# Two tiles scaled on GpSimd by the seed of a norm, one tile's squares summed there, the spatial weights turned on VectorE, and the mixer's sums a quarter later

## The chip, the core and the metric

The kernel runs on one core of a Trainium2 chip. The metric is the device time of one execution in microseconds (us); the numbers given are medians of several runs. The five engines of the core have queues of their own and meet through semaphores: TensorE (PE in the profile, with its weight loads as PEld), VectorE (DVE), ScalarE (ACT), GpSimd (POOL) and SyncE (SP), which issues the DMA of the weights.

## The reference

The program is one inference step of a trunk of two layers, each with a sequence mixer and a channel mixer. 256 positions of a prompt and 8 single positions of other sequences, 264 columns in all, share the weights. Cut to what matters here:

```
def rmsnorm(x, g):
    return x * rsqrt(mean(x * x) + EPS) * g
for i in range(2):
    h  = rmsnorm(x, g_mix_pre[i])
    op = even(h) if i == 0 else cmlp(h)          # i == 0: window attention beside a gated convolution
    x  = x + rmsnorm(op, g_mix_post[i])
    h  = rmsnorm(x, g_ffn_pre[i])
    a  = relu(h @ w_ffn_up[i])
    x  = x + rmsnorm((a * a) @ w_ffn_down[i], g_ffn_post[i])

def cmlp(h):
    u, v = split(gelu(h @ w_in))
    v    = layernorm(v, ln_g, ln_b)              # mean, centring, mean of squares, rsqrt, scale
    mix  = tril(w_s) @ v + b_s                   # 16 groups, chunks of 128 positions
    return (u * mix) @ w_out
```

D_MODEL is 2048 and FFN_W 8192. Everything is float32.

## The kernel before

The residual x lies in SBUF as 16 tiles of 128 channels by 264 columns (T), in 8 pairs (PAIRS); y, of the same shape, holds the output of a sublayer. Every product is made of float32 numbers split into two parts of fewer bits, hi and lo: hi by hi, lo by hi, hi by lo (L1615, L1616, L1617). The weights come in blocks of 256 columns; a block is worked in four quarters (NQ) of four k-tiles each (QK), 24 matmuls a quarter. SyncE loads a quarter into `raw`, ScalarE rounds it to `whi` (L648), VectorE makes `wlo` = raw - whi (L1073, and L1081 for the wave below; `next_lo` in the code), for a block to come, quarter by quarter, so that both engines run beside TensorE all the time. `take_block` and `take_tail` bring a finished block from PSUM to y.

Between two sublayers stands a norm seam, numbered k: k=0 behind the even mixer, k=1 behind the first FFN, k=2 behind the spatial mixer (cmlp); k=3 is the end. GpSimd sums the squares of y pair by pair into `acc_post` (L532, L535), folds its two halves (L525) and multiplies y by the norm's gain (`gain`, L547; the last pair, TAIL, by itself). The last block is not in that sum: its two tiles of squares are `sq_tail`, made by ScalarE (L671 and L673; at k=1 L676 and L678). TensorE adds over channels by matmuls with a constant matrix: `statistic`, L1687 with `acc_post` and L1691 with `sq_tail`. ScalarE takes the inverse root, a rough seed `tmp` (L631; at k=1 L637, of a variance that VectorE forms first, L1094). VectorE improves it to `rs_post` by L1102 and L1103 and a last step L1104, and makes y*rs (L1143) and x + y (L1144) for tiles 0 and 1 one by one, then for pairs (L1132, L1137). ScalarE rounds the new normed x to `hhi` (L690), VectorE makes `hlo` (L1108).

TensorE does not wait for all of it: in `wave` it runs some matmuls whose result is thrown away (`warm`, L1645; 16, 10 and 22 at k=0, 1, 2), and then takes two blocks at once, k-tile pair by k-tile pair (L1660, L1661, L1671), 24 matmuls a pair, as the pairs of x come in. The second pair waits for the second `hhi`.

In cmlp the gelu of the second half is v. Its sum over channels is asked for by TensorE after the first quarter (b, q) = (0, 0) of the first block behind it (ST_MEAN, an L1687 with `acc_post`, the fold being GpSimd's L525); VectorE copies it (L1563) and subtracts it from y's pairs, two in each quarter of that block (L1566); ScalarE squares them, GpSimd adds the squares (L535, `acc_pre`), and TensorE asks for their sum after quarter (1, 3) of the next block (ST_LN). The mixer's input has one more such sum, ST_PRE2, asked for after quarter (0, 3) of its first whole block. The spatial weights `w_s` are turned by TensorE in the seam k=1 (`turn_ws`, 32 matmul passes, L1921) and copied by ScalarE. At the end the squares are summed by position instead (`token_statistic`, L1698, matmuls of one column).

## Time and profile before

| | us |
|---|---|
| median of 3 runs | 2172.39 (2170.96 to 2174.66) |
| the profiled execution | 2173.65 |
| its span, from the first to the last instruction | 2171.9 |
| TensorE busy | 2139.7 (99% of the span, 17667 matmuls) |
| VectorE busy | 1284.2 (59%) |
| ScalarE busy | 984.7 (45%) |
| GpSimd busy | 211.0 (10%) |
| mean granted clock of TensorE | 0.997 of full speed |

Busy time is counted by engine and overlaps between engines. The profiled execution's time is 1.75 us over its span: what lies before the first and behind the last instruction.

### The profile page before, as it was taken

The page shows a single profiled execution, that of the slowest core. Times are in us where ns is not written, and L with a number is a line of the kernel's source. Part 1 is how long each engine was busy: PE and PEld are TensorE (multiplying, and loading weights), DVE is VectorE, ACT ScalarE, POOL GpSimd, SP SyncE. Part 2 cuts the span into 40 slices and gives each one's busy share as a digit, 9 for nine tenths or more (in the row PEclk, how much of TensorE's full clock was granted, in tenths as well). Part 3 has the DMA queues.
Part 4 walks back from the last instruction along what each step waited for, and adds up shares of the span by engine and source line. Part 5 has one row for each costly group of instructions (what it writes and reads, how often), then busy time and mean ns, then how long its engine had stood idle before and what let it go on. Part 6 is the DMA issues. An engine that isn't in the chain of part 4 may idle for free.

```text
span 2171.9 us, 42899 instructions
## 1 busy us (share of the span) xinstructions
PE 2139.7 (99%) x17667; PEld 2122.5 (98%) x17667; DVE 1284.2 (59%) x1453; ACT 984.7 (45%) x1229; POOL 211.0 (10%) x162
## 2 busy tenths in 40 slices
PE   7999999999999999999999999999999999999998
PEld 6999999999999999999999999999999999999998
DVE  6566757654554455455576675575455545546777
ACT  5544545443443344344455564444344434434443
POOL 3001212000000000011223201200000000000111
PEclk9999999999999999999999999999999999999999
DMA  7753455555555665565546555655555556556552
GB/s 223 231 190 129 156 174 175 173 176 186 182 180 187 196 187 177 182 186 176 189 141 210 161 172 176 193 155 176 188 179 180 187 177 186 178 183 185 175 182 90
DMA packets 380792, 386.99 MB, mean 178 GB/s; under 512 B 6820, under 2 KB 378588, under 8 KB 380574
## 3 DMA queue, kind: packets, MB, share of 16 engines
q1 hardware_dynamic: 374610, 379.96, 56.6%
q10 hardware_dynamic: 6100, 5.87, 0.8%
q8 instruction: 60, 0.98, 0.2%
q14 instruction: 22, 0.18, 0.0%
HBM read 380.10 MB, written 5.71 MB: 178 GB/s over the span
## 4 chain that ended last, share of the span: by engine, by line
PE 93%; DVE 4%; POOL 1%; ACT 1%; issue 0%; DMA 0%; DVEq 0%; SPq 0%; POOLq 0%; ACTq 0%
PE ps L1615 30%; PE ps L1617 29%; PE ps L1616 29%; DVE hlo L1108 1%; PE ps L1660 1%; PE ps L1661 1%; PE ps L1671 1%; DVE wlo L1073 1%; POOL acc_pre L535 1%; DVE region L1360 0%; PE ps L2017 0%; ACT whi L648 0%; DVE xlo L1081 0%; PE ps L1863 0%; PE ps L1849 0%
## 5 line engine op out<-in xcount | busy, mean ns | idle before, releaser
L1073 DVE TENSOR_TENSOR wlo<-raw,whi 128x1024 fp32r<-128x1024 f32 x688 | 867.6, 1266 | 717.4 <-ACT whi L648 716.2
L648 ACT ACTIVATE whi<-raw 128x1024 fp32r<-128x1024 f32 x688 | 727.5, 1060 | 1014.8 <-PE ps L1617 1011.1
L1615 PE MATMUL ps<-hhi,whi 128*128 128x264 f32 x2944 | 842.6, 286 | 6.9 <-DVE hlo L1108 4.2
L1616 PE MATMUL ps<-hlo,whi 128*128 128x264 f32 x2944 | 835.1, 284 | 0.0
L1617 PE MATMUL ps<-hhi,wlo 128*128 128x264 f32 x2944 | 835.0, 284 | 0.0
L1615 PE MATMUL ps<-ahi,whi 128*128 128x264 f32 x2528 | 717.2, 284 | 0.4 <-DVE wlo L1073 0.4
L1616 PE MATMUL ps<-alo,whi 128*128 128x264 f32 x2528 | 715.4, 283 | 0.0
L1617 PE MATMUL ps<-ahi,wlo 128*128 128x264 f32 x2528 | 715.4, 283 | 0.0
L1615 PEld LDWEIGHTS ps<-hhi,whi 128*128 128x128 f32 x2944 | 555.5, 189 | 13.2 <-issue 6.5
L1617 PEld LDWEIGHTS ps<-hhi,wlo 128*128 128x128 f32 x2944 | 555.3, 189 | 0.0
L1616 PEld LDWEIGHTS ps<-hlo,whi 128*128 128x128 f32 x2944 | 555.1, 189 | 0.1
L1615 PEld LDWEIGHTS ps<-ahi,whi 128*128 128x128 f32 x2528 | 475.3, 188 | 1.1 <-DVE wlo L1073 0.6
L1617 PEld LDWEIGHTS ps<-ahi,wlo 128*128 128x128 f32 x2528 | 475.3, 188 | 0.0
L1616 PEld LDWEIGHTS ps<-alo,whi 128*128 128x128 f32 x2528 | 474.9, 188 | 0.0
L532 POOL COPY acc_pre<-sq 128x528 f32<-128x528 f32 x5 | 5.1, 1013 | 761.7 <-ACT sq L915 716.4
L535 POOL TENSOR_TENSOR acc_pre<-acc_pre,sq 128x528 f32<-128x528 f32 x35 | 52.2, 1490 | 155.6 <-ACT sq L915 140.3
L1326 DVE TENSOR_TENSOR y<-y,ps 128x528 f32 (+1 forms) x62 | 43.7, 704 | 39.2 <-PE ps L1617 39.1
L1411 DVE TENSOR_SCALAR region<-ps 128x528 f32<-128x528 f32 x64 | 45.3, 708 | 34.7 <-PE ps L1617 33.7
L535 POOL TENSOR_TENSOR acc_post<-acc_post,sq 128x528 f32<-128x528 f32 x24 | 40.6, 1692 | 213.5 <-ACT sq L682 213.5
L690 ACT ACTIVATE hhi<-x,gains 128x264 fp32r<-128x264 f32 x64 | 29.8, 508 | 42.7 <-DVE x L1137 33.4
L1415 DVE TENSOR_TENSOR alo<-region,ahi 128x528 f32 (+1 forms) x64 | 45.3, 708 | 5.0 <-ACT ahi L897 5.0
L896 ACT ACTIVATE region<-region 128x528 f32<-128x528 f32 x64 | 40.4, 632 | 9.2 <-DVE region L1411 9.2
(243 smaller groups left out, 1080.3 us busy)
## 6 DMA issues: line engine op xcount, KB each, us to landing
raw<-in_w_ffn_up_dram SPq DMA_DIRECT2D x128, 1024.0 KB, 5.6
raw<-in_w_ffn_down_dram SPq DMA_DIRECT2D x128, 1024.0 KB, 5.3
raw<-in_w_in_even_dram SPq DMA_DIRECT2D x36, 1024.0 KB, 5.1
raw<-in_w_in_cmlp_dram SPq DMA_DIRECT2D x32, 1024.0 KB, 5.5
raw<-in_w_out_even_dram SPq DMA_DIRECT2D x16, 1024.0 KB, 5.3
raw<-in_w_out_cmlp_dram SPq DMA_DIRECT2D x16, 1024.0 KB, 5.2
region<-in_x_prompt_dram SPq DMA_DIRECT2D x4, 512.0 KB, 7.9
out_y_prompt_dram<-region SPq DMA_DIRECT2D x7, 256.0 KB
```

The costliest lines, as they stand in the source:

```text
L535: pool.tensor_tensor(acc[:, :, :], acc[:, :, :], sq[:, s % 2], ALU.add).then_inc(sq_used, 1)
L648: act.activation(whi[:, QK * q:QK * q + QK, :], raw[:, 2 * par + q // 2, k, :], ACT.Copy).then_inc(w_hi_ready, 1)
L690: ins = act.activation(hhi[:, t, :], x[:, t, :], ACT.Copy, scale=gains[:, G_PRE[k], t:t + 1])
L896: act.activation(asq[:, :, :], relu[:, :, :], ACT.Square).then_inc(asq_ready, 1)
L1073: dve.tensor_tensor(wlo[:, QK * q:QK * q + QK, :], raw[:, 2 * par + q // 2, k, :], whi[:, QK * q:QK * q + QK, :].bitcast(F32), ALU.subtrac ...
L1108: ins = dve.scalar_tensor_tensor(out=hlo[:, t, :], in0=x[:, t, :], scalar=gains[:, G_PRE[k], t:t + 1], in1=hhi[:, t, :].bitcast(F32), op0= ...
L1326: dve.tensor_tensor(dst, dst, pair(par), ALU.add).then_inc(taken, 1)
L1411: dve.tensor_scalar(relu[:, :, :], pair(par), 0.0, None, ALU.max).then_inc(taken, 1)
L1415: dve.tensor_tensor(alo[:, bass.ds(4 * i + 2 * par, 2), :], asq[:, :, :], ahi[:, bass.ds(4 * i + 2 * par, 2), :].bitcast(F32), ALU.subtrac ...
L1615: pe.matmul(out, whi[:, k, cols], hi[:, k, ::-1], start=(k == 0), stop=False)
L1616: pe.matmul(out, whi[:, k, cols], lo[:, k, ::-1], start=False, stop=False)
L1617: mm = pe.matmul(out, wlo[:, k, cols], hi[:, k, ::-1], start=False, stop=(k == CH - 1))
```

## The change

- GpSimd adds the first tile of `sq_tail` to `acc_post`, which TensorE summed by itself; only then is `sums_ready` given. At k = 0, 1 and 2 GpSimd then waits for ScalarE's root and multiplies y's tiles 0 and 1 by the seed. The gain of the last pair stands behind that.
- VectorE makes the last Newton step and the product with y in one instruction for these two tiles (L1162 of the changed kernel); the step that forms `rs_post` for the other tiles follows behind the second of them (L1165).
- VectorE turns the spatial weights by 32x32 blocks in the last eight up blocks of the first FFN, two instructions to a block. TensorE's turns and ScalarE's two copies go; one matmul remains in the seam.
- `warm` becomes 13, 18 and 22. Small moves in the seams: ScalarE's table load stands ahead of the last early wave weights, and VectorE takes the tail at k=1 ahead of a wave wlo.
- ST_PRE2 is asked for after quarter (1, 0), ST_MEAN after (0, 1). The centring stands in quarters (0, 1) to (1, 0), the squares in (0, 2) to (1, 1). ST_LN stays after (1, 3).
- At the end six matmuls of `token_statistic` move from before the last quarter into those behind it.

```diff
@@ class constants
+        ROOT_POST = {0: 2, 1: 3, 2: 6}
+        CENTRE_AT = {(0, 1): (0, 1), (0, 2): (2, 3), (0, 3): (4, 5), (1, 0): (6, 7)}
+        SQUARE_AT = {(0, 2): (0, 1), (0, 3): (2, 3), (1, 0): (4, 5), (1, 1): (6, 7)}
@@ GpSimd, residual(k)
                 sum_squares(acc_post, MIX_POST[k][0], TAIL, gain)
+                pool.wait_ge(tail_ready, 2 * k + 1)
+                pool.tensor_tensor(acc_post[:, 0, :], acc_post[:, 0, :], sq_tail[:, 0, :], ALU.add
+                                   ).then_inc(sums_ready, 1)
+                if k in ROOT_POST:
+                    pool.wait_ge(gained, PAIRS * k + 1)
+                    pool.wait_ge(root_ready, ROOT_POST[k])
+                    for t in range(2):
+                        pool.tensor_tensor(y[:, t, :], y[:, t, :], tmp[:, :], ALU.mult).then_inc(seeded, 1)
                 pool.wait_ge(tail_ready, 2 * k + 2)
                 pool.wait_ge(taken, AFTER[k])
                 gain(TAIL)
@@ ScalarE
                     for t in WAVE_EARLY:
+                        if t == WAVE_EARLY[-1]:
+                            act.activation(small[:, 41:42], eps_col, ACT.Abs_reciprocal_sqrt)
                         wave_hi(n // 2 + 1, k, t)
-                    act.activation(small[:, 41:42], eps_col, ACT.Abs_reciprocal_sqrt)
...
-                    if b == 0:
-                        for c in (2 * q, 2 * q + 1):
+                    if (b, q) in SQUARE_AT:
+                        for c in SQUARE_AT[b, q]:
                             act.wait_ge(centred, c + 1)
@@ VectorE, norm_residual
                 for t in range(2):
-                    step(dve.tensor_tensor(y[:, t, :], y[:, t, :], rs_post[:, :], ALU.mult))
+                    dve.wait_ge(seeded, 2 * k + t + 1)
+                    step(dve.scalar_tensor_tensor(out=y[:, t, :], in0=rs_post[:, :], scalar=1.5, in1=y[:, t, :],
+                                                  op0=ALU.add, op1=ALU.mult))
                     dve.tensor_tensor(x[:, t, :], x[:, t, :], y[:, t, :], ALU.add).then_inc(x_added_v, 1)
+                dve.scalar_tensor_tensor(out=rs_post[:, :], in0=rs_post[:, :], scalar=1.5, in1=tmp[:, :], op0=ALU.add,
+                                         op1=ALU.mult).then_inc(post_ready, 1)
+                dve.wait_ge(post_ready, k + 1)
@@ VectorE, the last eight up blocks of the first FFN
+            def turn_ws(b):
+                for q_in in (2 * (b % 2), 2 * (b % 2) + 1):
+                    ins = turn_sub(ws_flat, ws_raw, b // 2, q_in, 0, CH, SUB * (b // 2))
+                if b == UNIT - 1:
+                    ins.then_inc(ws_ready, 1)
@@ VectorE, the spatial mixer
-                    if b == 0:
-                        if q == 0:
+                    if (b, q) in CENTRE_AT:
+                        if CENTRE_AT[b, q][0] == 0:
                             dve.wait_ge(stat_ready, ST_MEAN + 1)
                             step(dve.tensor_copy(rs_post[:, :], ps_stat))
-                        for c in (2 * q, 2 * q + 1):
+                        for c in CENTRE_AT[b, q]:
@@ TensorE, statistic
-                    for j in range(2):
-                        pe.wait_ge(tail_ready, 2 * k + j + 1)
-                        mm = pe.matmul(ps_stat, mean_w[:, :], sq_tail[:, j, :], start=False, stop=(j == 1))
+                    pe.wait_ge(tail_ready, 2 * k + 2)
+                    mm = pe.matmul(ps_stat, mean_w[:, :], sq_tail[:, 1, :], start=False, stop=True)
@@ TensorE, the mixer
-                    if (par, q) == (0, 3):
+                    if (par, q) == (1, 0):
                         pe.wait_ge(sums_ready, ST_PRE2 + 1)
                         statistic(acc_pre)
...
-                    if (b, q) == (0, 0):
+                    if (b, q) == (0, 1):
                         pe.wait_ge(sums_ready, ST_MEAN + 1)
                         statistic(acc_post)
```

How instructions stand now is seen on two engines. First GpSimd, in the seam k=0: the last of its squares, the fold and the gains, before:

```order
L535 TENSOR_TENSOR acc_post<-acc_post,sq 128x528
L525 TENSOR_TENSOR acc_post<-acc_post 128x264
L547 TENSOR_TENSOR y<-y,gains 128x528 x2
L558 MEMSET y 128x4224
```

and with the change:

```order
L541 TENSOR_TENSOR acc_post<-acc_post,sq 128x528
L531 TENSOR_TENSOR acc_post<-acc_post 128x264
L556 TENSOR_TENSOR y<-y,gains 128x528
L561 TENSOR_TENSOR acc_post<-acc_post,sq_tail 128x264
L567 TENSOR_TENSOR y<-y,tmp 128x264 x2
L556 TENSOR_TENSOR y<-y,gains 128x528
L575 MEMSET y 128x4224
```

The sum of a tail tile (L561) and the two products with the seed (L567) have come between the last two gains.

On VectorE, in the same seam, from the first Newton step to the second pair's sum into x, before:

```order
L1102 SCALAR_TENSOR_TENSOR rs_post<-tmp 128x264
L1103 SCALAR_TENSOR_TENSOR rs_post<-ps,rs_post 128x264
L1104 SCALAR_TENSOR_TENSOR rs_post<-rs_post,tmp 128x264
L1143 TENSOR_TENSOR y<-y,rs_post 128x264
L1144 TENSOR_TENSOR x<-x,y 128x264
L1143 TENSOR_TENSOR y<-y,rs_post 128x264
L1144 TENSOR_TENSOR x<-x,y 128x264
L1108 SCALAR_TENSOR_TENSOR hlo<-x,gains,hhi 128x264
L1132 TENSOR_TENSOR y<-y,rs_post 128x528
L1108 SCALAR_TENSOR_TENSOR hlo<-x,gains,hhi 128x264
L1137 TENSOR_TENSOR x<-x,y 128x528
```

and with the change:

```order
L1114 SCALAR_TENSOR_TENSOR rs_post<-tmp 128x264
L1115 SCALAR_TENSOR_TENSOR rs_post<-ps,rs_post 128x264
L1162 SCALAR_TENSOR_TENSOR y<-rs_post,y 128x264
L1164 TENSOR_TENSOR x<-x,y 128x264
L1162 SCALAR_TENSOR_TENSOR y<-rs_post,y 128x264
L1164 TENSOR_TENSOR x<-x,y 128x264
L1165 SCALAR_TENSOR_TENSOR rs_post<-rs_post,tmp 128x264
L1119 SCALAR_TENSOR_TENSOR hlo<-x,gains,hhi 128x264
L1150 TENSOR_TENSOR y<-y,rs_post 128x528
L1119 SCALAR_TENSOR_TENSOR hlo<-x,gains,hhi 128x264
L1155 TENSOR_TENSOR x<-x,y 128x528
```

The last Newton step has moved from the third place to the seventh; there are eleven instructions in both.

VectorE again, in the layer norm, from the wlo of the first quarter on (L1563 copies the mean, L1566 centres a pair), before:

```order
L1073 TENSOR_TENSOR wlo<-raw,whi 128x4x256
L1563 COPY rs_post<-ps 128x264
L1566 TENSOR_TENSOR y<-y,rs_post 128x528 x2
L1073 TENSOR_TENSOR wlo<-raw,whi 128x4x256
L1566 TENSOR_TENSOR y<-y,rs_post 128x528 x2
```

and with the change:

```order
L1080 TENSOR_TENSOR wlo<-raw,whi 128x4x256 x2
L1598 COPY rs_post<-ps 128x264
L1601 TENSOR_TENSOR y<-y,rs_post 128x528 x2
L1080 TENSOR_TENSOR wlo<-raw,whi 128x4x256
L1601 TENSOR_TENSOR y<-y,rs_post 128x528 x2
```

One more wlo stands ahead of the copy.

## Rows read from the trace of the kernel before

**Rows 1.** Page, part 1: busy us (share of the span) xinstructions
```profile
PE 2139.7 (99%) x17667; PEld 2122.5 (98%) x17667; DVE 1284.2 (59%) x1453; ACT 984.7 (45%) x1229; POOL 211.0 (10%) x162
```

**Rows 2.** Waits of TensorE: engine, line, releaser; us in total, times, longest
```profile
PE ps L1687 <- POOL acc_pre L525: 3.1, 2, 1.6
PE ps L1691 <- ACT sq_tail L676: 0.6, 1, 0.6
```

**Rows 3.** Timeline of TensorE, first seam: start us, us, instruction, count, idle before
```profile
363.01 0.61 PE L1687 MATMUL ps<-acc_post,mean_w 128*128 128x264 f32 x2
363.45 1.05 PE L1691 MATMUL ps<-sq_tail,mean_w 128*128 128x264 f32 x4
...
371.30 0.39 PE L1660 MATMUL ps<-hhi,xhi 128*128 128x264 f32 x1
```

**Rows 4.** Timelines of VectorE, ScalarE and GpSimd, first seam
```profile
359.88 3.48 DVE L1081 TENSOR_TENSOR wlo<-raw,whi 128x1024 fp32r<-128x1024 f32 x3
364.54 0.48 ACT L631 ACTIVATE tmp<-ps,small 128x264 f32<-128x264 f32 x1 [0.94 <-PE ps L1691]
365.06 0.51 DVE L1102 SCALAR_TENSOR_TENSOR rs_post<-tmp 128x264 f32<-128x264 f32 x1 [0.99 <-ACT tmp L631]
...
369.59 0.70 DVE L1137 TENSOR_TENSOR x<-x,y 128x528 f32<-128x528 f32 x1
364.21 1.07 POOL L547 TENSOR_TENSOR y<-y,gains 128x528 f32<-128x528 f32 x1 [5.33 <-DVE y L1344]
```

**Rows 5.** Timelines of GpSimd, VectorE and TensorE, second seam
```profile
1109.58 1.07 POOL L547 TENSOR_TENSOR y<-y,gains 128x528 f32<-128x528 f32 x1 [5.70 <-ACT sq_tail L678]
1110.41 0.43 DVE L1094 SCALAR_TENSOR_TENSOR var<-rs_pre,ps 128x264 f32<-128x264 f32 x1 [1.36 <-PE ps L1691]
1115.02 0.28 PE L1660 MATMUL ps<-hhi,xhi 128*128 128x264 f32 x1
...
1117.93 0.28 PE L1660 MATMUL ps<-hhi,xhi 128*128 128x264 f32 x1
```

**Rows 6.** Timelines in the layer norm, and the lines view of wlo
```profile
1215.08 0.71 PE L1687 MATMUL ps<-acc_post,mean_w 128*128 128x264 f32 x2 [1.51 <-POOL acc_post L525]
1237.50 0.71 PE L1687 MATMUL ps<-acc_pre,mean_w 128*128 128x264 f32 x2 [1.51 <-POOL acc_pre L525]
1216.49 1.33 DVE L1566 TENSOR_TENSOR y<-y,rs_post 128x528 f32<-128x528 f32 x2
1224.01 2.33 DVE L1073 TENSOR_TENSOR wlo<-raw,whi 128x1024 fp32r<-128x1024 f32 x1 [1.66 <-ACT whi L648]
1231.51 1.31 DVE L1566 TENSOR_TENSOR y<-y,rs_post 128x528 f32<-128x528 f32 x2
1214.29 0.74 POOL L525 TENSOR_TENSOR acc_post<-acc_post 128x264 f32<-128x264 f32 x1
1222.49 2.77 POOL L535 TENSOR_TENSOR acc_pre<-acc_pre,sq 128x528 f32<-128x528 f32 x2 [2.46 <-ACT sq L1007]
L1073 DVE TENSOR_TENSOR wlo<-raw,whi x688: 1210/1226/2408, 15.0 to 2148.1; 128x1024 fp32r<-128x1024 f32 x172
```

**Rows 7.** TensorE's timeline; windows, busy by engine, then the granted clock, DMA share, GB/s
```profile
170.69 4.29 PE L1815 MATMUL ps<-region 128*128 128x8 f32 x32
...
174.84 0.57 PE L1615 MATMUL ps<-hhi,whi 128*128 128x264 f32 x1
173.50:180.30 6.80, 6.80 (x33) 6.80 (x33) 0.80 (x2) 1.03 (x5) 1.93 (x2) 0.50 0.55 178
1235.00:1239.00 4.00, 2.49 (x19) 2.21 (x18) 3.98 (x3) 3.98 (x4) 2.37 (x2) 1.00 0.40 140
```

**Rows 8.** Window in the first FFN (PE, PEld, DVE, ACT, POOL); timeline, last FFN
```profile
400.00:520.00 120.00, 120.00 (x1001) 120.00 (x1000) 63.75 (x60) 50.71 (x55) 0.00 (x0) 1.00 0.61 191
1986.52 2.84 DVE L1360 STREAM_TRANSPOSE region<-x 32x512 f32<-32x512 f32 x4
```

**Rows 9.** Timeline of TensorE at the end of the last FFN
```profile
2154.98 0.72 PE L1698 MATMUL ps<-mean_w,acc_post 128*128 128x1 f32 x6
```

More of the change, by code:

```diff
@@ L188, in build @@
         ws_t = part(4224, CH, P)
+        ws_flat = part(4224, CH * P)
         b_bc = part(4224 + 2048, CH, P)
@@ L537, in sum_squares @@
                         pool.wait_ge(sq_used, s + 1)
-                        fold(acc)
+                        if after:
+                            step(fold(acc))
+                        else:
+                            fold(acc).then_inc(sums_ready, 1)
                     if after:
@@ L612, in _ @@
             pool.wait_ge(v_summed, PAIRS)
-            fold(acc_post)
+            fold(acc_post).then_inc(sums_ready, 1)
             sum_squares(acc_pre, SQ_LN)
@@ L1100, in newton, with steps_to @@
             def newton(out, mean, eps, seed):
+                steps_to(out, mean, eps, seed)
+                return dve.scalar_tensor_tensor(out=out, in0=out, scalar=1.5, in1=seed, op0=ALU.add, op1=ALU.mult)
+            def steps_to(out, mean, eps, seed):
                 dve.wait_ge(root_ready, roots[0])
@@ L1103, in newton @@
                 step(dve.scalar_tensor_tensor(out=out, in0=mean, scalar=eps, in1=out, op0=ALU.add, op1=ALU.mult))
-                return dve.scalar_tensor_tensor(out=out, in0=out, scalar=1.5, in1=seed, op0=ALU.add, op1=ALU.mult)
             def lo_tile(k, t):
@@ L1353, in product_before_norm @@
                 take_block(P0 + UNIT // 2 - 1, 0, UNIT - 2, add)
-                for t in WAVE_EARLY:
+                for t in WAVE_EARLY[:-1]:
                     wave_lo(P0 + UNIT // 2, k, t)
+                if not add:
+                    wave_lo(P0 + UNIT // 2, k, WAVE_EARLY[-1])
                 take_tail(n0 + UNIT - 1, k, add)
+                if add:
+                    wave_lo(P0 + UNIT // 2, k, WAVE_EARLY[-1])
             def turn_sub(dst, src, q_out, q_in, k0, count, tok0):
@@ L1404, in last_product @@
                 turn_y_samples(2)
-                dve.wait_ge(stat_ready, ST_POST3 + 1)
-                step(dve.scalar_tensor_tensor(out=sum_tok, in0=pre_tok, scalar=EPS, in1=ps[:, 7, 3:6], op0=ALU.mult,
-                                              op1=ALU.add))
                 take_tail(N_END - 1, 3, True)
@@ L1447, in last_up_blocks @@
                     relu_lo(m0 + b, b // 2, par)
-                    if b == 0:
-                        wait_added(dve, 2, 0)
-                        wait_added(dve, 2, PAIRS - 1)
-                    turn_x_prompt(b)
-                turn_x_samples()
+                    if last:
+                        if b == 0:
+                            wait_added(dve, 2, 0)
+                            wait_added(dve, 2, PAIRS - 1)
+                        turn_x_prompt(b)
+                    else:
+                        if b == 0:
+                            dve.wait_ge(ws_masked, 1)
+                        turn_ws(b)
+                if last:
+                    turn_x_samples()
             def ffn(l, n0, last):
@@ L1578, in _ @@
             ffn(1, N_FFN[1], True)
+            dve.wait_ge(stat_ready, ST_POST3 + 1)
+            step(dve.scalar_tensor_tensor(out=sum_tok, in0=pre_tok, scalar=EPS, in1=ps[:, 0, 0:3], op0=ALU.mult,
+                                          op1=ALU.add))
             dve.wait_ge(stat_ready, ST_POST3 + 2)
-            step(dve.tensor_tensor(sum_tok, sum_tok, ps[:, 0, 0:3], ALU.add))
-            dve.wait_ge(stat_ready, ST_POST3 + 3)
             dve.tensor_tensor(var_tok, sum_tok, ps[:, 7, 6:9], ALU.add).then_inc(var_ready, 1)
@@ L1911, in _ @@
             mm.then_inc(z_turned, 1)
-            def turn_ws(r):
-                if r == 0:
-                    pe.wait_ge(ws_masked, 1)
-                    pe.wait_ge(z_out, 1)
-                else:
-                    pe.wait_ge(ws_ready, r)
-                for g in range(8):
-                    mm = pe.transpose(ps_s[:, g // 4, P * (g % 4):P * (g % 4) + P], ws_raw[:, 8 * r + g, :],
-                                      ident[:, :])
-                if r:
-                    mm = pe.matmul(ps[:, 6, 0:CH], mean_w[0:1, :], ws_raw[0:1, :, 0], start=True, stop=True)
-                mm.then_inc(ws_turned, 1)
             def ffn(l, n0):
@@ L1949, in ffn @@
                     post_statistic(1)
-                    turn_ws(0)
-                    turn_ws(1)
+                    pe.wait_ge(ws_masked, 1)
+                    pe.matmul(ps[:, 6, 0:CH], mean_w[0:1, :], ws_raw[0:1, :, 0], start=True, stop=True
+                              ).then_inc(ws_turned, 1)
                 else:
@@ L1969, in last_blocks @@
                 turn_y(*Y_TURNS[0])
-                pe.wait_ge(tail_ready, 7)
+                pe.wait_ge(sums_ready, ST_POST3 + 1)
                 pe.wait_ge(taken, N_END - 1)
-                token_statistic((sq_tail[:, 0, :],), ps[:, 0, 0:3])
+                token_statistic((acc_post[:, 0, :],), ps[:, 0, 0:3])
                 pe.wait_ge(tail_ready, 8)
@@ L1988, in _ @@
             ffn(0, N_FFN[0])
-            wave(N_CIN, hhi, hlo, 2, 10)
+            wave(N_CIN, hhi, hlo, 2, 18)
             for par in range(2):
```

57 lines of the change are left out of this document (25 added, 32 removed).

## The prediction

> **What bounds the kernel now.** The page's first part says it at once: TensorE is busy 99% of the span [rows 1], so time can be lost or won only where it waits, and the share column cannot say where that is. The waits of TensorE by releaser come next [rows 2]. Two lines touch the change: GpSimd's sum `acc_pre` (3.1 us in two waits, the longer 1.6) and 0.6 us for a square of the tail; the wait for `acc_post`, once 1.51 us, stands in the timeline of the layer norm [rows 6]. The reader is to see that each is short and that they lie in the norm seams and in the mixer. The timelines of TensorE [rows 3] and of the three engines that feed it [rows 4] in the seam behind the even mixer give the order there: statistic, ScalarE's root, VectorE's two Newton steps and a third, the product, the sum into x, ScalarE's hhi, and only then may TensorE go on. The second pair of normed tiles is started at 371.30 [rows 3], just after VectorE's sum of x ends at 369.59 + 0.70 = 370.29 and ScalarE has rounded its two tiles [rows 4]: the chain of the *second* pair sets the end there, not that of the first, which the change shortens.
>
> **GpSimd and VectorE exclude each other.** At the same place VectorE's L1102 takes 0.51 us [rows 4], where an instruction of that size takes 0.43 [rows 5]. GpSimd's L547 runs from 364.21 to 365.28; 365.28 - 0.13 + 0.43 = 365.58, which is where L1102 ends (365.57); the 0.13 is read from this pair. In the mixer one of 688 wlo, whose median is 1226 ns, takes 2.33 us from 1224.01; GpSimd's adds end at 1222.49 + 2.77 = 1225.26, and 1225.26 - 0.13 + 1.23 = 1226.36 against the observed 1226.34 [rows 6]. So an instruction of one engine that comes while the other holds the operands' port waits to its end, less 0.13 us, and then takes its own time. VectorE's L1094, which has one operand in PSUM, took 0.43 us in the middle of a GpSimd product [rows 5]: with a PSUM operand there is no such wait. The change sets three GpSimd instructions with two SBUF operands right into VectorE's chain; I cost it by this rule.
>
> **Seams after the even mixer and after the spatial mixer (k=0 and 2).** Removed: one TensorE pair of `sq_tail`, 363.45 - 363.01 = 0.44 us [rows 3]. Added: GpSimd's sum of that tile, with the duration of the fold of the same size, 0.74 us at 1214.29 [rows 6] (0.75 below, rounded up). The tile is ready while VectorE's three wlo run to 359.88 + 3.48 = 363.36 [rows 4], so the sum ends at 363.36 - 0.13 + 0.75 = 363.98 and the statistic starts at about 364.03 instead of 363.01: 1.02 - 0.44 = 0.58 us later. If GpSimd came ahead of the last wlo the seam would gain 0.24.
> Count now from the root's end R (364.54 + 0.48). Before, the second pair's sum into x ends at R + 5.27. After, first Newton step R + 0.04 to 0.47; GpSimd's first seed product waits for it and ends at 0.47 - 0.13 + 0.75 = R + 1.09; the second Newton step reads PSUM and is not delayed; the second seed product is issued at R + 1.04, ahead of VectorE's first fused product, and ends at R + 1.79; the fused product ends at 1.79 - 0.13 + 0.43 = R + 2.09; GpSimd's gain of the last pair, which ran ahead of the root before (364.21 [rows 4]) and now stands behind the seeds, waits for it and ends at 2.09 - 0.13 + 1.07 = R + 3.03; the sum into x then ends at R + 3.33, against R + 2.41 before. From there VectorE has the same instructions as before and the third Newton step besides (0.46): the second pair's sum ends 1.38 later. Together 0.58 + 1.38 = **+2.0 us for each of the two seams**. Without collisions the seeds would give nothing here, since VectorE has as many instructions up to the second pair as before (the third step moved, it did not vanish); so the bounds are -0.24 and +2.0, and I take the upper, which is what the rows' rule gives.
> The Trainium skill (GPSIMD Engine Reference, section 3.1) gives a two-operand GpSimd sum about 2.6 cycles an element at 1.2 GHz; for 264 elements an estimate by that page is 0.57 us, the row says 0.74. By the page each seam would be shorter by some 0.4 us; the row decides.
>
> **Seam before the spatial mixer (k=1).** The 0.6 us wait for the tail's square [rows 2] goes for the most part, as VectorE takes the tail ahead of a wlo: root 0.35 earlier (an estimate, that wait less the extra hop). Here the variance lies in SBUF, so every Newton step collides, and GpSimd comes first (its wait on the root is the shorter by some hundredths): seed, step, seed, step, gain, product, sum alternate, and by the same arithmetic x's first tile is 1.3 later and, with the moved step, the second pair 1.75. That makes 1.75 - 0.35 = 1.4. TensorE started pair 0 at 1115.02 and pair 1 2.91 us later [rows 5], which is its own work for a pair (2.92 us), with a few tenths to spare. **+1.2 us**; bounds -0.7 (no collision; the transposes that held the start are gone) and +1.4. The 32 transposes and the two copies stood in this seam alone; beside the chain they are worth what the -0.7 holds.
>
> **VectorE turns the spatial weights.** Sixteen instructions of 32x512, 0.71 us each (2.84 for four), two in each of eight blocks of the first FFN. In that stretch TensorE runs a matmul in 120.00/1001 = 0.12 us, so a block of 96 takes 11.5 us, and VectorE is busy 63.75 of 120 us: 6.1 us a block, 7.5 with the turns [rows 8]; the four at 1986.52 stand in one such block of the last FFN. **0**; upper bound 0.7, one of them ahead of one late wlo.
>
> **The mixer's first sum, a quarter later.** `acc_pre`'s wait of 1.6 us in rows 2 goes, since a quarter of TensorE's work, 24 matmuls of 0.12 us [rows 8] or 2.89 us, is put ahead of it. The next quarter still needs its wlo: **-1.5 us** (bounds -1.6 and -0.5).
>
> **The layer norm's two sums.** The mean's wait of 1.51 us [rows 6] goes in the same way. But the centring starts from that sum: before, at 1216.49, or 2.9 us after the first quarter ended (1215.08 - 1.51 = 1213.57). After, the sum stands behind the second quarter, VectorE makes that quarter's wlo first, and the centring starts 5.7 us after that same end. From centring's start to the squares' sum the loop is bound by the shared port: four periods of (1231.51 - 1216.49)/3 = 5.0 us [rows 6], in each two centrings of 0.67, a wlo of 1.22 and two GpSimd adds of 1.3 (2.77 for two, one blocked start in it), which is more than a quarter of TensorE. Before, the sum was ready at 1237.50, 23.9 after 1213.57; after, 5.7 + 21.0 = 26.7, less about half a microsecond as the last squares have no wlo beside them: 26.1. The place where TensorE asks for it did not move in the program, and it arrives there 1.51 earlier, at 20.8 instead of 22.3. So TensorE waits 26.1 - 20.8 = 5.3 us where it waited 1.51 [rows 6]: net 5.3 - 1.5 - 1.5 = **+2.2 us** (bounds -3.0, where the port does not bind and both waits go, and +2.8).
>
> **The clock after that wait.** The granted clock was 0.50 from 173.50 to 180.30; what TensorE did before it fell were 32 tiny matmuls of 4.29 us; full quarters began again at 174.84 [rows 7]. Over 5.46 us of full matmuls half speed costs 2.7 us. Behind the 1.51 us wait of the layer norm the clock stayed at 1.00 [rows 7]. A wait of 5.3 us is longer than the tiny matmuls: **+2.7 us** (bounds 0 and 3.4, half of the 6.8 us).
> The Trainium skill (TensorE: Matmul & The Clock Gate, section HAM oscillation) says that idle gaps between stretches of matmuls, too, bring the clock down; no row of this kernel shows it, since its gaps are short. By the page the sum is +8.1, without it +5.4.
>
> **The end.** The six token matmuls at 2154.98 (0.72 us with the last one's run-out, which overlaps what follows [rows 9]) leave the path: **-0.55**, bounds -0.7 and 0.
>
> Sum: 2.0 + 2.0 + 1.2 - 1.5 + 2.2 + 2.7 - 0.55 = +8.05 us. On the profiled execution of 2173.65 us (span 2171.9, 1.75 around it) that is 2181.7; that execution lies 1.26 over the median of the three runs, 2172.4, so the median becomes **2180.4**.
>
> **Rivals.** First, on the other side: *the port does not bind*. If GpSimd's short instructions find it free, the seams give -0.24, -0.24 and -0.7, the mixer -1.5 and -3.0, the end -0.55: -6.2, or 2166.1 us. For it speaks that VectorE is idle 41% of the time; against it the blocked instructions of rows 4 and 6, in the very stretches. It decides where the squares' sum is ready within 20.8 us of the first quarter's end. Second, *half of it binds*: GpSimd's tail sum comes ahead of the last wlo (-0.8 a seam), the layer norm waits some 3 us and the clock holds: +1 to +4, about 2175. For it: the tile and the last wlo come within a few tenths of each other. Third, *all waits as forecast, but the clock holds*: +5.4, 2177.8. Fourth, *the clock also falls at the seams*, where TensorE's waits grow by about 2 us: 3.4 more for one, 2187 to 2191 for one to three of them; against it the warm matmuls that fill these seams.
>
> **Numbers.** The forecast 0.42, the first rival 0.18, the second 0.17, the third 0.18, the fourth 0.05. About 0.2%, or 4.3 us, is what a measurement of this kernel can tell from no change: below 2168.1 lies the first rival (0.18), between that and 2176.7 the second and a little of the first (0.18 in all), above it the rest (0.64). The likeliest case by itself spans 2177 to 2184. The range goes from 2167 to 2186: most of the first rival's upper half is in, the fourth is out.
>
> **What would show it.** In the profile after: a wait of TensorE for `acc_pre` at the layer norm's squares of about 5 us, with a slice of granted clock under 1.00 behind it (a wait under 2 us refutes the step). GpSimd's L567 at over 0.9 us and VectorE's L1162 and L1164 above 0.43 at k=0, 1 and 2; all at their own durations would refute the port's rule. The second pair of each seam 1 to 2 us later after `last_quarter` than before. No wait for `acc_pre` at the mixer's first sum and none for `acc_post`. Wrong would be the whole if the layer norm's wait were gone: then the sum turns negative.

## The result, and the profile after

Six runs of the changed kernel have a median of 2180.39 us (2179.05 to 2183.08), six of the kernel before 2171.89 us (2170.96 to 2174.66): ratio 1.0038, 95% interval [1.0028, 1.0047]. The change costs 8.5 us; 8.05 were forecast. On another chip, run once more, it was 2180.47 against 2172.15 us. The profiled execution took 2179.66 us, span 2177.9.

The page's first part and the waits of TensorE by releaser answer to [rows 1, 2]:

```profile
PE 2138.7 (98%) x17644; PEld 2120.8 (97%) x17644; DVE 1301.9 (60%) x1468; ACT 983.2 (45%) x1227; POOL 228.4 (10%) x172
PE ps L1696 <- ACT hhi L707: 7.2, 6, 2.5
PE ps L1723 <- POOL acc_pre L531: 5.2, 1, 5.2
...
PE ps L1723 <- POOL acc_post L561: 2.5, 3, 0.9
```

TensorE's busy time is nearly the same as before, and it waits more. The wait for `acc_pre` that stood twice with 1.5 us each is now one of 5.2, that for `acc_post` has moved from the layer norm into the seams (three of up to 0.9, on GpSimd's new sum L561), and the normed tile is waited for six times, 7.2 us in all, where it was 1.8 in two.

The seam behind the even mixer, timelines of the four engines, to be laid beside [rows 3, 4]:

```profile
363.24 0.68 PE L1723 MATMUL ps<-acc_post,mean_w 128*128 128x264 f32 x2 [0.94 <-POOL acc_post L561]
...
368.88 0.36 PE L1696 MATMUL ps<-hhi,xhi 128*128 128x264 f32 x1 [2.06 <-ACT hhi L707]
...
372.52 0.39 PE L1696 MATMUL ps<-hhi,xhi 128*128 128x264 f32 x1 [0.27 <-ACT hhi L707]
364.41 0.48 ACT L648 ACTIVATE tmp<-ps,small 128x264 f32<-128x264 f32 x1 [1.68 <-PE ps L1726]
359.02 3.48 DVE L1088 TENSOR_TENSOR wlo<-raw,whi 128x1024 fp32r<-128x1024 f32 x3
...
366.10 0.87 DVE L1162 SCALAR_TENSOR_TENSOR y<-rs_post,y 128x264 f32<-128x264 f32 x1 [0.27 <-POOL y L567]
367.00 1.18 DVE L1164 TENSOR_TENSOR x<-x,y 128x264 f32<-128x264 f32 x1
...
370.80 0.70 DVE L1155 TENSOR_TENSOR x<-x,y 128x528 f32<-128x528 f32 x1
361.36 1.74 POOL L561 TENSOR_TENSOR acc_post<-acc_post,sq_tail 128x264 f32<-128x264 f32 x1 [3.35 <-ACT sq_tail L688]
365.03 1.64 POOL L567 TENSOR_TENSOR y<-y,tmp 128x264 f32<-128x264 f32 x2 [1.93 <-ACT tmp L648]
366.64 1.25 POOL L556 TENSOR_TENSOR y<-y,gains 128x528 f32<-128x528 f32 x1
```

VectorE's fused product of tile 0 takes 0.87 us and its sum into x 1.18, where instructions of this size take 0.43; GpSimd's seed products and its gain stand in the same microseconds. The root ends at 364.41 + 0.48 = 364.89 = R. The forecast put the product's end at R + 2.09, the sum's at R + 3.33 and the second pair's sum at R + 6.65; they are at 366.97 = R + 2.08, 368.18 = R + 3.29 and 371.50 = R + 6.61. GpSimd's tail sum took 1.74 us because a wlo held the port: the three wlo (L1088) end at 362.50, and 362.50 - 0.13 + 0.74 = 363.11, where the sum ends at 363.10. TensorE waited 0.94 for it.

The layer norm, timelines and, below, windows with the granted clock, beside [rows 6, 7]:

```profile
1240.41 1.25 PE L1723 MATMUL ps<-acc_pre,mean_w 128*128 128x264 f32 x2 [5.18 <-POOL acc_pre L531]
1220.22 1.33 DVE L1601 TENSOR_TENSOR y<-y,rs_post 128x528 f32<-128x528 f32 x2
...
1231.71 3.57 DVE L1601 TENSOR_TENSOR y<-y,rs_post 128x528 f32<-128x528 f32 x2
1230.79 7.89 POOL L541 TENSOR_TENSOR acc_pre<-acc_pre,sq 128x528 f32<-128x528 f32 x4 [1.32 <-ACT sq L1014]
1217.80:1235.20 17.40, 17.40 (x145) 17.23 (x143) 16.08 (x14) 9.59 (x13) 10.58 (x7) 1.00 0.46 144
...
1235.00:1240.40 5.40, 0.24 (x2) 0.03 (x1) 5.40 (x5) 3.82 (x4) 5.14 (x3) 0.72 0.26 60
1240.40:1242.50 2.10, 2.08 (x7) 1.88 (x8) 1.40 (x2) 0.78 (x2) 0.00 (x0) 0.50 0.99 345
1242.50:1246.00 3.50, 3.50 (x25) 3.50 (x23) 1.01 (x3) 1.73 (x3) 0.00 (x0) 0.75 0.90 270
1246.00:1250.00 4.00, 4.00 (x36) 4.00 (x35) 1.82 (x3) 2.24 (x3) 0.00 (x0) 1.00 0.09 31
```

The centring starts at 1220.22, and a pair of centrings that took 1.31 to 1.33 us before takes up to 3.57, four adds of GpSimd 7.89: each waits for the other. TensorE asks for the sum at 1240.41 - 5.18 = 1235.23 and gets it 5.18 us later. The clock falls to 0.50 within that wait, not behind it: a mean of 0.72 over the 5.40 us to 1240.40 is 3.0 us of half clock. It stays at 0.50 to 1242.50, and a mean of 0.75 over the next 3.50 us is 1.75 us more: some 6.9 us in all, of which 3.85 lie behind the wait.

To see what each place cost, take one matmul behind each of them in both traces (starts in us) and the difference:

| matmul | before | after | difference | step |
|---|---|---|---|---|
| first of the blocks behind the attention | 181.90 | 181.04 | -0.86 | (see below) |
| second pair, seam k=0 | 371.30 | 372.52 | +1.22 | +2.08 |
| second pair, seam k=1 | 1117.93 | 1120.05 | +2.12 | +0.90 |
| second quarter behind the mixer's first sum | 1155.86 | 1156.90 | +1.04 | -1.08 |
| first behind the layer norm's squares | 1237.86 | 1241.09 | +3.23 | +2.19 |
| the same quarter, when the clock is back | 1239.61 | 1244.30 | +4.69 | +1.46 |
| second pair, seam k=2 | 1420.23 | 1426.97 | +6.74 | +2.05 |
| last of the last quarter | 2158.44 | 2164.50 | +6.06 | -0.68 |

The steps from the second on sum to +6.92: that is what the change costs between these two executions. The -0.86 ahead of it is 0.73 of later start and -1.59 of clock behind the attention, at a place that the change does not touch. There the kernel before has 6.8 us of half clock [rows 7]; the windows of the changed kernel have 3.4 (0.24 x 2 x 7.00, nearly all of it in the second):

```profile
168.00:176.00 8.00, 8.00 (x70) 8.00 (x70) 5.65 (x6) 4.19 (x11) 5.28 (x3) 0.99 0.42 134
176.00:183.00 7.00, 7.00 (x49) 6.71 (x49) 2.41 (x5) 2.32 (x4) 0.20 (x1) 0.76 0.45 148
```

The medians differ by 8.5 us, 2.5 more than the two profiled executions: that of the kernel before took 1.76 us more than its median, that of the changed kernel 0.73 less. The medians themselves lie between groups: of the changed kernel's six executions three took 2179.05 to 2179.66 us, two 2181.11 and 2181.25 and one 2183.08, and none took 2180.39. The 31 executions of the kernel before that ran beside the first four experiments stand in three groups, 2170.4 to 2171.1, 2172.0 to 2172.4 and 2173.5 to 2173.9 us, about 1.5 us apart.

### The profile page after: what moved, and what is told of

Read it like the earlier page. It is cut to its first block, busy times and chain, and to the rows that moved or that the text cites. A ratio compares the mean times of both kernels' runs of the same rounds, so it can differ in the third digit from the quotient of the medians.

```text
span 2177.9 us, 42819 instructions
## 1 busy us (share of the span) xinstructions
PE 2138.7 (98%) x17644; PEld 2120.8 (97%) x17644; DVE 1301.9 (60%) x1468; ACT 983.2 (45%) x1227; POOL 228.4 (10%) x172
## 4 chain that ended last, share of the span: by engine, by line
PE 93%; DVE 4%; POOL 1%; ACT 1%; issue 0%; DMA 0%; DVEq 0%; SPq 0%; POOLq 0%; ACTq 0%
PE ps L1651 30%; PE ps L1653 29%; PE ps L1652 29%; DVE hlo L1119 1%; POOL acc_pre L541 1%; PE ps L1696 1%; DVE wlo L1080 1%; PE ps L1697 1%; PE ps L1707 1%; DVE region L1387 0%; PE ps L2036 0%; DMA region<-in_x_sample_dram 0%; DVE xlo L1088 0%; PE ps L1898 0%; ACT hhi L707 0%
## 5 line engine op out<-in xcount | busy, mean ns | idle before, releaser
L541 POOL TENSOR_TENSOR acc_pre<-acc_pre,sq 128x528 f32<-128x528 f32 x35 | 58.5, 1671 | 147.4 <-ACT sq L921 137.9
```

Source lines behind the costliest of these rows:

```text
L541: pool.tensor_tensor(acc[:, :, :], acc[:, :, :], sq[:, s % 2], ALU.add).then_inc(sq_used, 1)
```

## The experiments

Each ran beside the kernel before on the same chip in five rounds; differences are of medians, against the kernel before of that call (2172.11 for the first four, 2172.25 for the next three, 2172.15 for the last two). The table behind the last experiment has the same differences read from the profiles.

**The seeds back on VectorE.** GpSimd's two products (L567) go, VectorE does as before:

```diff
-                if k in ROOT_POST:
-                    pool.wait_ge(gained, PAIRS * k + 1)
-                    pool.wait_ge(root_ready, ROOT_POST[k])
-                    for t in range(2):
-                        pool.tensor_tensor(y[:, t, :], y[:, t, :], tmp[:, :], ALU.mult).then_inc(seeded, 1)
...
-                    step(dve.scalar_tensor_tensor(out=y[:, t, :], in0=rs_post[:, :], scalar=1.5, in1=y[:, t, :],
-                                                  op0=ALU.add, op1=ALU.mult))
+                    step(dve.tensor_tensor(y[:, t, :], y[:, t, :], rs_post[:, :], ALU.mult))
...
```

> The changed kernel with the two products by the seed taken off GpSimd again: VectorE makes all three Newton steps and then the products, as before the change; the tail's sum on GpSimd, the later mixer sums and the rest stay. Theory (the seeds collide with VectorE on the port): each seam's second pair comes 1.2 to 1.4 us earlier, so about 4.0 us less than the changed kernel's +8.5 over the kernel before: +4.5 us (ratio 1.0020), and VectorE's product and sum of tile 0 at 0.43 us again. Rival one (the seams are late by the tail's sum alone, the seeds are hidden): +8.5 us. Rival two (the seeds shorten the chain, the rest costs more): over +9.5 us.

Measured 2174.65 us, +2.5, ratio 1.0013 [1.0004, 1.0022]: 5.7 us less than the changed kernel, more than the 4.0 expected. VectorE's timeline in the first seam:

```profile
367.29 0.43 DVE L1149 TENSOR_TENSOR y<-y,rs_post 128x264 f32<-128x264 f32 x1
367.76 0.43 DVE L1150 TENSOR_TENSOR x<-x,y 128x264 f32<-128x264 f32 x1
```

Both take 0.43 us again, and tile 0 is in x at 368.19, which is the root's end 365.84 + 2.35. In the profiles the steps of the three second pairs are 0.67, -0.69 and 0.60 here and 2.08, 0.90 and 2.05 in the changed kernel: 1.4, 1.6 and 1.45 us less, 4.45 together, a little over the 4.0 that the theory named. The whole of the profile is 4.6 us shorter; the other 1.1 show only in the medians. TensorE's waits for the first normed tile are 1.1, 1.3 and 0.9 us here and 2.1, 2.5 and 1.9 in the changed kernel.

**The mean in its first quarter.** The tables and the place of ST_MEAN as before the change:

```diff
-        CENTRE_AT = {(0, 1): (0, 1), (0, 2): (2, 3), (0, 3): (4, 5), (1, 0): (6, 7)}
-        SQUARE_AT = {(0, 2): (0, 1), (0, 3): (2, 3), (1, 0): (4, 5), (1, 1): (6, 7)}
+        CENTRE_AT = {(0, 0): (0, 1), (0, 1): (2, 3), (0, 2): (4, 5), (0, 3): (6, 7)}
+        SQUARE_AT = {(0, 0): (0, 1), (0, 1): (2, 3), (0, 2): (4, 5), (0, 3): (6, 7)}
...
-                    if (b, q) == (0, 1):
+                    if (b, q) == (0, 0):
                         pe.wait_ge(sums_ready, ST_MEAN + 1)
```

> The changed kernel with the layer norm's mean, centring and squares in the quarters that they had before the change. Theory (the later centring makes the wait at the squares' sum, and the wait makes the clock fall): the two waits of about 1.5 us come back, the one of 5.2 goes, and no half clock behind it: 2.2 us and 1.5 to 2.7 us of clock less than the changed kernel's +8.5: +3.6 to +4.8 us (ratio 1.0017 to 1.0022). Rival one (the wait costs but the clock is noise): +6.3 us. Rival two (the layer norm is even, all of the loss is in the seams): +8.5 us.

Measured 2176.95 us, +4.8, ratio 1.0020 [1.0011, 1.0029], at the upper end of the theory. The waits of TensorE:

```profile
PE ps L1723 <- POOL acc_post L531: 1.5, 1, 1.5
PE ps L1723 <- POOL acc_pre L531: 1.5, 1, 1.5
```

The one of 5.2 us is gone, and two of 1.5 are back. The move of the mean therefore cost 3.4 us against the changed kernel's own median, 3.7 by the differences to the kernel before, and 3.65 between the profiles.

**Thrown-away matmuls in the layer norm's wait.**

```diff
                     if (b, q) == (1, 3):
+                        pe.wait_ge(taken, n)
+                        for i in range(38):
+                            pe.matmul(ps[:, 2 * (1 - n % 2) + i % 2, 0:T][:, ::-1], hhi[:, i % QK, 0:P],
+                                      hhi[:, i % QK, ::-1], start=True, stop=True)
                         pe.wait_ge(sums_ready, ST_LN + 1)
```

> The changed kernel with 38 matmuls of thrown-away result (4.6 us of TensorE's work) put ahead of the wait for the layer norm's squares, so that the wait of 5.2 us is filled and not shortened. Theory (the idle wait makes the granted clock fall): clock 1.00 behind it, 1.5 to 2.7 us less than the changed kernel: +5.8 to +7.0 us over the kernel before (ratio 1.0027 to 1.0032). Rival one (the clock falls for another reason, or the fall costs nothing): +8.5 us with 0.50 in the windows behind the wait. Rival two (the dummies delay the statistic): over +8.5 us.

Measured 2178.26 us, +6.2, ratio 1.0027 [1.0017, 1.0037]: within the theory. Windows of its trace, the last three columns being granted clock, DMA share and GB/s:

```profile
368.80:372.09 3.29, 3.29 (x17) 3.29 (x16) 2.88 (x7) 1.15 (x3) 0.00 (x0) 0.50 0.04 13
1117.05:1119.69 2.64, 2.64 (x13) 2.64 (x13) 2.60 (x6) 0.64 (x2) 0.00 (x0) 0.50 0.02 6
1240.00:1244.00 4.00, 3.38 (x27) 3.18 (x26) 3.16 (x6) 2.41 (x3) 0.70 (x1) 1.00 0.87 264
```

The sum comes as late, with 0.6 us of the wait left idle, and behind it the clock is 1.00. In this execution, however, it was 0.50 in two stretches that follow waits of 2.1 and 2.5 us in the first and second seam. In the profile of the changed kernel the same seams, with waits of the same length, have 1.00:

```profile
369.00:376.00 7.00, 6.73 (x52) 6.36 (x53) 6.59 (x12) 2.36 (x5) 0.00 (x0) 1.00 0.05 16
1112.00:1120.00 8.00, 5.31 (x41) 4.75 (x39) 7.22 (x12) 3.08 (x6) 3.11 (x3) 1.00 0.55 183
```

So the clock falls there in some executions only, which was forecast as a rival and not as a part of the sum. The falls cost less than the 1.2 and 1.5 us that the expectation of the filled seams, below, names: the second pairs stand 0.9 and 0.65 us later than in the changed kernel (steps +2.97 and +1.55), and the second delay is made up ahead of the mixer's first sum (step -1.79 instead of -1.08; the wait of 0.42 for a wlo is gone there). That leaves 0.8 us for both.

**Only the parts that gain.** From the changed kernel the seeds, the tail sum in the seams and the later mean are taken out, and the squares' sum is asked for a quarter later:

```diff
-                    if (b, q) == (1, 3):
+                    if (b, q) == (2, 0):
                         pe.wait_ge(sums_ready, ST_LN + 1)
                         statistic(acc_pre)
...
```

> Only the parts that the sum counts as gains: mixer sum a quarter later, turns of the spatial weights on VectorE, the merged sums at the end; the seeds and the tail's sum are back on VectorE and TensorE, the mean stands in its first quarter, and besides the sum of the squares is asked for one quarter later, after (2, 0), with its root and Newton steps. Theory: -1.1 to -1.5 for the mixer's first sum, -1.5 to -1.7 for the squares (their wait of 1.51 us is shorter than a quarter), -0.6 at the end, 0 to -0.5 in the second seam: -3.2 to -4.3 us under the kernel before, 2167.6 to 2168.7 us (ratio 0.9980 to 0.9985). Rival (each removed wait comes back at the next instruction that needs the same result): within 1 us of the kernel before.

Measured 2169.50 us, -2.6, ratio 0.9987 [0.9978, 0.9996]: faster than both kernels, by less than expected. TensorE's wait where the gain is missing:

```profile
1232.29 0.36 PE L1635 MATMUL ps<-hhi,whi 128*128 128x264 f32 x1 [0.99 <-DVE wlo L1076]
1230.33 4.64 DVE L1076 TENSOR_TENSOR wlo<-raw,whi 128x1024 fp32r<-128x1024 f32 x3 [2.20 <-ACT whi L661]
```

The wait for the squares is gone, but GpSimd's last adds now stand beside wlo of the next block (three of them take 4.64 us), and TensorE waits 0.99 for one of those. Of the 1.5 to 1.7 us expected there, 0.5 came.

**The tail's first tile back on TensorE.**

```diff
-                    pe.wait_ge(tail_ready, 2 * k + 2)
-                    mm = pe.matmul(ps_stat, mean_w[:, :], sq_tail[:, 1, :], start=False, stop=True)
+                    for j in range(2):
+                        pe.wait_ge(tail_ready, 2 * k + j + 1)
+                        mm = pe.matmul(ps_stat, mean_w[:, :], sq_tail[:, j, :], start=False, stop=(j == 1))
...
```

> The changed kernel with the tail's first tile of squares summed by TensorE again at k = 0, 1 and 2 (GpSimd's extra sum stays only at the end). Theory (that sum makes the statistic about 0.6 us later, as it ends after the last wlo or after its own hop): 0.5 to 0.7 us less in each of the three seams, 1.5 to 2.1 us less than the changed kernel's +8.5 over the kernel before: +6.4 to +7.0 us (ratio 1.0030 to 1.0032). Rival (the statistic waits for the second tile of the tail anyway): +8.5 us.

Measured 2178.63 us, +6.4, ratio 1.0027 [1.0016, 1.0038]: 1.8 us less by medians, as the theory has it. The profiles do not bear it out in full: the steps of the seams are 1.36, 0.73 and 1.77, which is 0.7, 0.2 and 0.3 us less than in the changed kernel, 1.2 in all. The theory's 0.5 to 0.7 holds in the first seam alone; what takes the rest in the other two was not looked into.

**The gain ahead of the seeds.** GpSimd's gain of the last pair and its waits stand before the seed products again, where they stood before the change:

```diff
+                pool.wait_ge(tail_ready, 2 * k + 2)
+                pool.wait_ge(taken, AFTER[k])
+                gain(TAIL)
                 if k in ROOT_POST:
...
-                pool.wait_ge(tail_ready, 2 * k + 2)
-                pool.wait_ge(taken, AFTER[k])
-                gain(TAIL)
```

> The changed kernel with GpSimd's gain of the last pair ahead of the two products by the seed, where it stood before the change. Theory (that gain collides with VectorE's product of tile 0 and its sum into x, and costs 0.8 us a seam; ahead of the root it collides with at most the first Newton step, 0.1 to 0.2): 0.6 to 0.8 us less in each of three seams, 1.8 to 2.4 us less than the changed kernel: +6.1 to +6.7 us (ratio 1.0028 to 1.0031), VectorE's L1164 of tile 0 at 0.43 us. Rival one (the seeds then start late behind the gain, which gives it back): +8.5 us. Rival two (no collision there): +8.5 us and unchanged durations.

Measured 2178.47 us, +6.2, ratio 1.0028 [1.0017, 1.0038]: as the theory has it. Timelines of its first seam:

```profile
365.69 0.87 DVE L1162 SCALAR_TENSOR_TENSOR y<-rs_post,y 128x264 f32<-128x264 f32 x1 [0.28 <-POOL y L570]
366.60 0.43 DVE L1164 TENSOR_TENSOR x<-x,y 128x264 f32<-128x264 f32 x1
362.92 1.06 POOL L556 TENSOR_TENSOR y<-y,gains 128x528 f32<-128x528 f32 x1 [0.23 <-DVE y L1367]
364.63 1.65 POOL L570 TENSOR_TENSOR y<-y,tmp 128x264 f32<-128x264 f32 x2 [0.64 <-ACT tmp L648]
```

With the gain out of the way, the sum of tile 0 takes 0.43 us instead of 1.18; the product is still blocked by the seeds. In the profiles the seams are 0.7, 0.7 and 0.6 us shorter, 2.0 in all.

**Thrown-away matmuls in the seams.**

```diff
-                wave(n0, hhi, hlo, 2 * l + 1, 22 if l else 13)
+                wave(n0, hhi, hlo, 2 * l + 1, 36 if l else 29)
...
-            wave(N_CIN, hhi, hlo, 2, 18)
+            wave(N_CIN, hhi, hlo, 2, 36)
```

> The changed kernel with more matmuls of thrown-away result in the three seams, 29, 36 and 36 in place of 13, 18 and 22, so that the waits of 1.9 to 2.5 us there are filled but not longer. Theory (those waits let the clock fall at a seam in some executions, as the profile of the run with dummies in the mixer's wait showed at two seams, 1.2 and 1.5 us lost): clock 1.00 at every seam in the profile, the slowest executions of the changed kernel (over 2181 us) do not come back, median 0 to 1.0 us less: +7.5 to +8.5 us (ratio 1.0034 to 1.0039). Rival (the spread has another cause): the same spread, 2179 to 2183 us.

Measured 2179.27 us, +7.0, ratio 1.0030 [1.0018, 1.0042], six executions from 2178.77 to 2180.19: 1.1 to 1.5 us less than the changed kernel's median, and none over 2181. The waits for the first normed tile are 0.1 to 0.3 us; the second pair comes no earlier, so what is saved is not waiting time. It is not seen in the profiles either: the steps of the three seams are 2.08, 0.93 and 2.03 with them filled and 2.08, 0.90 and 2.05 without, since the clock was 1.00 there in both, and the whole differs by 0.05 us. With six runs against six the medians alone do not settle it, so both were run once more, now with all four waits filled.

**The changed kernel once more, and all four waits filled**, the last two edits with thrown-away matmuls together:

> The changed kernel once more, beside the next run on the same chip, for the spread of its executions. Theory (at a seam's wait of 2 us the clock falls in some executions and not in others): median 2179.5 to 2181.0 us, single executions from 2178.5 to 2183, some over 2180.5. Rival (the slow executions were an accident of the first chip): all within 1 us of 2179.5.

> The changed kernel with thrown-away matmuls in all four long waits, the three seams (29, 36, 36) and the layer norm (38). Theory (the fall of the clock costs 1.1 to 1.5 us behind the layer norm in every execution and about 1 us more at the seams on the average): the granted clock 1.00 in all four places, 2.0 to 2.8 us less than the changed kernel beside it, 2177.2 to 2178.4 us (ratio 1.0023 to 1.0029), and single executions within 1.5 us of each other. Rival (the clock costs something at the layer norm alone): 1.1 to 1.5 us less, 2179 us, with the spread of the changed kernel.

The changed kernel came to 2180.47 us (2179.33 to 2180.85 in five executions), ratio 1.0041 [1.0027, 1.0054]; the filled one to 2177.63 us, ratio 1.0027 [1.0016, 1.0037], six of its eight executions between 2177.56 and 2177.64 and two at 2179.14 and 2179.28. Both are where the expectations had them, to within 0.04 us for the difference; the filled executions differ by 1.7 us and not by under 1.5. The windows of the filled one over the first seam and behind the layer norm:

```profile
369.00:376.00 7.00, 6.61 (x51) 6.06 (x50) 6.56 (x13) 2.88 (x6) 0.00 (x0) 1.00 0.21 70
1242.00:1246.00 4.00, 4.00 (x35) 4.00 (x34) 1.84 (x4) 3.27 (x4) 0.00 (x0) 1.00 0.83 259
```

The clock is 1.00 in both, and the data come as late as they did. By medians the kernel is 2.8 us faster. Not all of that is the clock in the filled waits. The profiled execution is the one of 2179.14 us: its clock is 1.00 in all four places, but behind the attention it has 6.8 us of half clock, where the changed kernel's two profiles have 3.4. How far that reaches shows when every profile is read over the same stretch, from the first matmul of the blocks behind the attention (181.90 before) to the last of the last quarter (2158.44 before):

| run | half clock behind the attention, us | this stretch against the kernel before | against the changed kernel |
|---|---|---|---|
| the changed kernel | 3.4 | +6.92 | |
| the changed kernel once more | 3.4 | +6.94 | +0.02 |
| seeds back on VectorE | 6.8 | +2.32 | -4.60 |
| mean in its first quarter | 6.8 | +3.27 | -3.65 |
| layer norm's wait filled | 3.4 | +5.98 | -0.94 (0.8 lost in two seams) |
| only the parts that gain | none | -3.10 | -10.02 |
| tail's first tile on TensorE | 6.8 | +5.73 | -1.19 |
| gain ahead of the seeds | 3.4 | +4.88 | -2.04 |
| seams filled | 3.4 | +6.87 | -0.05 |
| all four filled | 6.8 | +5.19 | -1.73 |

The changed kernel repeats to 0.02 us, where the medians' intervals are some 2 us wide. In the kernel before the stretch of half clock behind the attention is 6.8 us. Ahead of the table's stretch, a profile with 3.4 is 1.6 us shorter than one with 6.8, and the one with none 3.1. That is the distance of the groups in which the executions stand, so a median moves with the number that happen to fall into each. (That the groups are this stretch is inferred from the profiles, one to a run; the other executions left no trace.) The filled waits are thus worth 1.7 us, all of it at the layer norm; the other 1.1 of the 2.8 is a matter of which executions the medians are. Four of the changed kernel's five took 1.1 to 1.5 us more than its profiled one; whether by the longer half clock behind the attention or by a fall in a seam, no trace tells.

## Why the prediction was right, point by point

| step | forecast | traces | runs |
|---|---|---|---|
| seams k=0 and k=2 | +2.0 each | +2.08, +2.05 | without the seeds 1.4 less each (profiles) |
| seam k=1 | +1.2 | +0.90 | without the seeds 1.6 less (profile) |
| mixer's first sum | -1.5 | -1.08 | -1.1 in eight more profiles |
| layer norm's waits | +2.2 | +2.19, of it 0.3 clock | +1.9 with that wait filled (profile) |
| clock behind them | +2.7 | +1.46 and that 0.3 | 1.7 with all waits filled (profiles) |
| clock at the seams | 0, a rival | 0 in this execution | 0.8 in the one profile with falls |
| the end | -0.55 | -0.68 | not run alone |
| turns on VectorE | 0 | 0.0 (+1.22 ahead of them, +1.21 at 1016.49 among the last) | not run alone |

**The port.** That GpSimd and VectorE shut each other out when both read two tiles from SBUF was read from two pairs of rows before the change, and with it every step of the first seam was placed within 0.05 us from the root on. Taking the seeds away gave back 4.45 us in the seams of the profiles, moving the gain alone 2.0, taking the tail sum away 1.2. In the second seam the prediction had GpSimd first at every turn, and that was wrong: VectorE's first Newton step (1112.28) came ahead of GpSimd's seed (1112.32), which shortened that chain by one collision; but the 0.35 us that the root was to gain did not come either, as TensorE waited 0.71 us for GpSimd's tail sum where it had waited 0.60 for a square. The two errors nearly cancel:

```profile
1110.09 0.71 PE L1723 MATMUL ps<-acc_post,mean_w 128*128 128x264 f32 x2 [0.71 <-POOL acc_post L561]
1112.28 0.43 DVE L1114 SCALAR_TENSOR_TENSOR rs_post<-tmp 128x264 f32<-128x264 f32 x1 [0.56 <-ACT tmp L654]
1112.75 0.87 DVE L1115 SCALAR_TENSOR_TENSOR rs_post<-var,rs_post 128x264 f32<-128x264 f32 x1
1109.30 0.74 POOL L561 TENSOR_TENSOR acc_post<-acc_post,sq_tail 128x264 f32<-128x264 f32 x1 [4.22 <-ACT sq_tail L693]
1112.32 1.90 POOL L567 TENSOR_TENSOR y<-y,tmp 128x264 f32<-128x264 f32 x2 [2.28 <-ACT tmp L654]
```

The Trainium skill's figure for a two-operand GpSimd sum (GPSIMD Engine Reference, section 3.1) gave an estimate of 0.57 us for 264 elements. The tail sum of the second seam, at 1109.30 above, ran unhindered and took 0.74; the row of before was the right price.

**The layer norm's waits** went nearly as written: centring from 1220.22, 5.8 us after the second quarter's first matmul at 1214.44 (5.7 after the first quarter's end were forecast), and 5.18 us of wait against 5.3. The rival in which the port does not bind would have had no such wait. Of the +2.19 at the first matmul behind it, 0.3 is the half clock, since with all waits filled that step is +1.9.

**The mixer's first sum** was over-counted: its wait of 1.57 went, but the next quarter's wlo, named in the prediction and not priced, is now the last to come. TensorE's timeline of the changed kernel there:

```profile
1153.35 0.36 PE L1651 MATMUL ps<-hhi,whi 128*128 128x264 f32 x1 [0.42 <-DVE wlo L1080]
```

**The clock** is the term that was mis-sized. It fell where the forecast had it, and for as long as in the rows that priced it: 6.9 us against 6.8 at 173.5. What the sum missed is that the half clock began inside the wait, where it costs nothing. Some 3.0 of the 6.9 us passed while TensorE was idle; 3.85 were left over matmuls, against 5.46 in the pricing. The first matmul behind the statistic is 0.3 us late by it; after that matmuls started 0.22 us apart instead of 0.12, 1.46 us more: 1.7 to 1.8 and not 2.7. The Trainium skill (TensorE: Matmul & The Clock Gate, section HAM oscillation) said that idle gaps bring the clock down. The rows agree, 1.00 ahead of the wait of 5.18 and 0.50 from within it. All six profiles with this wait unfilled and over 5 us long have the fall; the four in which it was shortened, moved or filled have none.

**The total.** The forecast's terms sum to 8.05 us; the two profiles differ by 6.92 over the stretch that the change touches. The clock is 0.9 to 1.0 of the 1.1 between them; the second seam and the layer norm's waits came out 0.3 lower each, the mixer's first sum 0.4 higher. That the medians nevertheless differ by 8.5, close to the forecast, is luck: the median of the changed kernel fell between two groups of its executions. That falls of the clock at the seams make up for the price that was too high at the layer norm is not shown: falls there were seen in one profile, at 0.8 us for two, and filling the seams changed nothing in a profile without them. The fourth rival, which is about those falls, had 3.4 us for each; its 2187 is the figure for two of them, one would have given 2183.8.

**Open.** The turns on VectorE and the merged sums at the end were not run apart; the version with only the gaining parts holds both. How often the clock falls at a seam, and whether filling the seams is worth anything on the average, cannot be told from one profile to a run and medians with intervals of 2 us.

## What to carry to other kernels

An engine that is idle most of the time is not free help when it reads the memory that the busy one reads: two short GpSimd products set into VectorE's critical chain, with a third behind them, made it 1.4 to 1.6 us longer in each seam, and the order on the idle engine (the gain ahead of or behind the seeds) was nearly half of that. A wait that is removed by asking later must be followed to the work that starts from the answer: here 1.5 us became 5.2, since the loop behind it was already slower than TensorE. Where a long wait of TensorE cannot be shortened, matmuls that do nothing may still pay: 1.7 us at the wait of 5.2. And when executions of one kernel stand in groups 1.5 us apart, an effect of that size is read from two traces over the same stretch, not from medians.

## What was not expected of the hardware

- A wait of TensorE of 2.1 to 2.5 us, some 4 us behind one of 0.7 to 0.9, was followed by a granted clock of 0.50 in two seams of one profile, and by 1.00 in the same seams of the changed kernel's two profiles, with the same waits. Such falls cost 0.9 and 0.65 us at their places, and later waits took up the second.
- The half clock at the wait of 5.18 us lasted some 6.9 us, as long as the 6.8 at 173.5 behind work of another kind, but began 3.0 us before the wait ended.
- The half clock behind the same 32 tiny matmuls of the attention lasted 6.8 us in five of the eleven profiles, 3.4 in five and was missing in one. Each step is worth 1.6 us of a 2172 us kernel, as much as several of the effects that were being measured.
